# Normalised attention heads turned by transposing DMA transfers in an encoder step on eight cores

### What is the reference?

```python
# fox_attention: per head, P = softmax(q.k * scale + Fq - F, masked), o = P @ v
o_attn = o_attn.transpose(0, 2, 1, 3).reshape(B, T, ATTN_DIM)
...
m = (jax.nn.sigmoid(z[..., OFF_GA:OFF_GC]) * o_attn
     + jax.nn.sigmoid(z[..., OFF_GC:IN_COLS]) * o_conv)
x = x + gt2[:, None, :] * (m @ w_out)
```

### What was edited?

The 40 groups of transposes on TensorE (32 of four, 8 of one, 136 in all) go; SyncE issues one transposing DMA transfer for each group, from OB into one of two new buffers OT, which lie in a free part of the residual's memory. The PSUM bank is no longer taken. `gate_out` reads OT in place of PSUM and stands five steps behind the transfer in the plan, where it stood one step behind the transposes. A `fin` that writes OB again waits for the transfer that read it, and a transfer waits for the `gate_out` that read its OT. The residual's last three blocks are asked back a little later in the plan, behind the last transfer, which is put two tiles earlier in the output projection.

```diff
     def transpose_out(c, tb, x_, nt_):
-        b = nxt_of("p", p_banks)
-        add("tr", c=c, tb=tb, ob=x_, nt=nt_, bank=b, free=list(emptied[b]))
-        ob_after[x_] = ("tr", c, tb)
-        held.add(b)
-        later(1, lambda: (gate_out(c, tb, b), held.discard(b)))
+        add("tr", c=c, tb=tb, ob=x_, nt=nt_, after=turned.get(x_))
+        ob_after[x_] = (c, tb)
+        later(5, lambda: gate_out(c, tb, x_))
...
-        add("gate_out", c=c, tb=tb, bank=b, first=(c, tb) not in conv_done)
+        add("gate_out", c=c, tb=tb, ob=x_, first=(c, tb) not in conv_done)
         attn_done.add((c, tb))
-        emptied[b] = [("dve", ("go", c, tb))]
+        turned[x_] = ("go", c, tb)
...
-    for tb in (2, 3, 4):
-        add("x_back", tb=tb, after=last_step[7])
...
-        if (tb, mo) == (0, 3):
+        if (tb, mo) == (0, 1):
             last_turn.pop()()
+            for t_ in (2, 3, 4):
+                add("x_back", tb=t_, after=last_step[7])
...
+        OT = [rxb(3 * CH + 17408 + 1024 * i, 512) for i in range(2)]
...
-                elif k == "tr":
-                    c, tb, b = t["c"], t["tb"], t["bank"]
-                    pe.wait_ge(dve_done, ("fin", c, tb, 1) if tb < 4 else ("sfin", c, 1))
-                    bank_free(t)
-                    pv = PB[b][:, 0:256].bitcast(BF16)
-                    for j in range(t["nt"]):
-                        ins = pe.e.transpose(pv[:, j * 128:(j + 1) * 128], OB[t["ob"]][:, j, :], ident_bf[:])
-                    ins.then_inc(*pe_done.mark(("tr", c, tb)))
...
-                    pv = PB[b][:, 0:256].bitcast(BF16)
-                    dve.wait_ge(pe_done, ("tr", c, tb))
+                    pv = OT[t["ob"]][:, :]
+                    dve.wait_ge(ob_turned[t["ob"]], (c, tb))
...
                         if t["after"] is not None:
-                            dve.wait_ge(pe_done, t["after"])
+                            dve.wait_ge(ob_turned[t["ob"]], t["after"])
...
                     if tb == 2:
-                        sp.wait_ge(pe_done, ("tr", 7, 3))
+                        sp.wait_ge(ob_turned[last_ob], (7, 3))
...
+                elif k == "tr":
+                    c, tb, x_, nt_ = t["c"], t["tb"], t["ob"], t["nt"]
+                    sp.wait_ge(dve_done, ("fin", c, tb, 1) if tb < 4 else ("sfin", c, 1))
+                    if t["after"] is not None:
+                        sp.wait_ge(dve_done, t["after"])
+                    sp.wait_ge(x_spilled[4], 0)
+                    s_.dma_start_transpose(
+                        out=OT[x_][:, 0:nt_ * 128].rearrange("p (j q) -> p j q", j=nt_),
+                        in_=OB[x_][:, 0:nt_, :].rearrange("p j f -> p (j f)")).then_inc(*ob_turned[x_].mark((c, tb)))
```

More of the change, by code:

```diff
@@ L674, in sample_steps, with gate_out @@
         return steps
+    turned = {}
     def transpose_out(c, tb, x_, nt_):
-        b = nxt_of("p", p_banks)
-        add("tr", c=c, tb=tb, ob=x_, nt=nt_, bank=b, free=list(emptied[b]))
-        ob_after[x_] = ("tr", c, tb)
-        held.add(b)
-        later(1, lambda: (gate_out(c, tb, b), held.discard(b)))
-    def gate_out(c, tb, b):
+        add("tr", c=c, tb=tb, ob=x_, nt=nt_, after=turned.get(x_))
+        ob_after[x_] = (c, tb)
+        later(5, lambda: gate_out(c, tb, x_))
+    def gate_out(c, tb, x_):
         while ("ga", c, tb) not in marks:
@@ L1105, in build_program @@
         stg_out = {i: sem("stg_%s%d_out" % i, 16) for i in STG}
+        ob_turned = [sem("ob%d_turned" % i, 16) for i in range(2)]
         y_out = sem("y_out", 16)
@@ L1109, in build_program @@
                    kc_in, vst_in, y_out, cv_out, *slot_in, *ada_in, *x_in, *lfc_in, *x_spilled, *fd_out,
-                   *row_in, *half_in, *kcrow_in, *stg_out.values()]
+                   *row_in, *half_in, *ob_turned, *kcrow_in, *stg_out.values()]
         def tensor_program(pe):
@@ L1489, in vector_program @@
             v = dve.e
+            rec_read = {}
             def own(key):
@@ L1724, in vector_program @@
                 elif k == "gate_out":
-                    c, tb, b = t["c"], t["tb"], t["bank"]
+                    c, tb = t["c"], t["tb"]
                     t0, n = TBS[tb]
-                    pv = PB[b][:, 0:256].bitcast(BF16)
-                    dve.wait_ge(pe_done, ("tr", c, tb))
+                    pv = OT[t["ob"]][:, :]
+                    dve.wait_ge(ob_turned[t["ob"]], (c, tb))
                     dve.wait_ge(act_done, ("ga", c, tb))
@@ L1751, in vector_program @@
                     dve.wait_ge(pe_done, ("V", t["n"]))
+                    if rr in rec_read:
+                        own(rec_read[rr])
+                    rec_read[rr] = ("fin", c, qb, hh)
                     v.reciprocal(out=rc, in_=ov[:, :, 64]).then_inc(*dve_done.mark(("rec", c, qb, hh)))
@@ L1765, in vector_program @@
                     dve.wait_ge(pe_done, ("V", t["n"]))
+                    if s in rec_read:
+                        own(rec_read[s])
+                    rec_read[s] = ("sfin", c, s)
                     v.reciprocal(out=rc, in_=PB[b][:, 0:132].rearrange("p (h d) -> p h d", h=2)[:, :, 64]).then_inc(
@@ L2095, in sync_program @@
                 sp.wait_ge(stg_out[i], key)
+        last_ob = [t["ob"] for t in plan if t["k"] == "tr" and (t["c"], t["tb"]) == (7, 3)][0]
         stg_last = {}
```

### Where does the old version spend its time?

How to read it: one execution, slowest core, us unless ns; L and a number is a source line. 1 busy time by engine, 2 the same in 40 slices (tenths; PEclk the granted TensorE clock), 3 DMA queues, 4 the chain that set the end, 5 groups by cost and what they waited for, 6 DMA issues and landing times.

```text
span 1846.7 us, 36310 instructions; the slowest of 8 cores (1840.9 to 1846.7 us)
## 1 busy us (share of the span) xinstructions
PE 1773.4 (96%) x13200; PEld 948.5 (51%) x13200; DVE 751.8 (41%) x1403; ACT 762.8 (41%) x1496; POOL 341.1 (18%) x576
## 2 busy tenths in 40 slices
PE   3899999999998999999999999999999999999996
PEld 1345545555454565656565665655444444544443
DVE  1353233212367455555555555554742123212254
ACT  2553100111366566665666666665751110111133
POOL 2012000111257221111211112112610000000043
PEclk9999999999999999999999999999999999999998
DMA  9804603895227231313232322333223210422022
GB/s 175 207 5 61 108 1 47 135 168 91 69 104 171 49 86 37 85 36 85 52 80 60 73 58 62 70 118 69 93 46 58 39 25 1 80 39 42 6 91 104
DMA packets 42645, 138.01 MB, mean 75 GB/s; under 512 B 5826, under 2 KB 8228, under 8 KB 39372
## 3 DMA queue, kind: packets, MB, share of 16 engines
q0 software_dynamic: 25456, 81.03, 26.5%
q1 hardware_dynamic: 17016, 54.65, 8.3%
HBM read 180.18 MB, written 36.22 MB: 117 GB/s over the span
## 4 chain that ended last, share of the span: by engine, by line
PE 90%; DMA 5%; DVE 2%; ACT 1%; issue 1%; POOL 0%; DVEq 0%; ACTq 0%; SPq 0%; POOLq 0%
PE pb L1193 33%; PE pb L1226 22%; PE pb L1215 20%; PE pb L1278 5%; PE pb L1292 4%; PE pb L1239 3%; DMA RG<-w_ada 2%; DMA RX<-xT 2%; PE pb L1274 1%; PE pb L1169 1%; DMA wsall<-w1i 1%; PE pb L1347 0%; PE pb L1314 0%; PE pb L1332 0%; DVE RX L1628 0%
## 5 line engine op out<-in xcount | busy, mean ns | idle before, releaser
L1193 PE MATMUL pb<-H,wsall 128*128 128x512 bf16 (+1 forms) x3488 | 645.3, 347 | 7.5 <-DMA wsall<-w1i 3.8
L1226 PE MATMUL pb<-H,wsall 128*128 128x512 bf16 (+1 forms) x2240 | 493.6, 347 | 7.0 <-ACT RX L1426 7.0
L1193 PEld LDWEIGHTS pb<-H,wsall 128*128 128x128 bf16 x3488 | 312.0, 98 | 338.7 <-issue 13.1
L1484 ACT ACTIVATE RG<-pb 128x512 bf16<-128x512 f32 (+3 forms) x688 | 343.7, 531 | 161.1 <-PE pb L1278 113.5
L1215 PE MATMUL pb<-RG,wsall 128*128 128x512 bf16 (+1 forms) x2080 | 387.9, 348 | 5.0 <-DVE RX L1601 2.8
L1414 ACT ACTIVATE tw<-pb 128x512 bf16<-128x512 f32 (+1 forms) x218 | 115.2, 530 | 600.3 <-PE pb L1193 592.4
L1571 DVE TENSOR_TENSOR RG<-pb,tw 128x512 bf16<-128x512 f32 (+1 forms) x218 | 132.6, 610 | 475.4 <-PE pb L1193 418.8
L1215 PEld LDWEIGHTS pb<-RG,wsall 128*128 128x128 bf16 x2080 | 186.6, 98 | 203.1 <-issue 8.3
L1226 PEld LDWEIGHTS pb<-H,wsall 128*128 128x128 bf16 x2240 | 197.4, 97 | 157.6 <-issue 12.4
L1292 PEld LDWEIGHTS pb<-RX,RG 128*128 128x128 bf16 x2176 | 140.3, 98 | 106.5 <-issue 7.0
L1278 PE MATMUL pb<-RX 68*128 68x512 bf16 (+1 forms) x570 | 189.5, 345 | 1.3 <-ACT RG L1484 1.3
(11 more groups left out here) (140 smaller groups left out, 1008.7 us busy)
## 6 DMA issues: line engine op xcount, KB each, us to landing
wsall<-w_in POOLq DMA_DIRECT2D x32, 512.0 KB, 6.4
wsall<-w_ada POOLq DMA_DIRECT2D x28, 512.0 KB, 12.3
wsall<-w1i POOLq DMA_DIRECT2D x22, 512.0 KB, 13.4
wsall<-w2i POOLq DMA_DIRECT2D x22, 512.0 KB, 9.0
RX<-xT SPq DMA_DIRECT2D x4, 2048.0 KB, 11.0
xs<-RX SPq DMA_DIRECT2D x4, 2048.0 KB, 7.0
kT<-RX SPq DMA_DIRECT2D x32, 256.0 KB, 2.1
vo<-RX SPq DMA_DIRECT2D x32, 256.0 KB, 2.4
```

The source lines that it names most:

```text
L1193: ins = mm(PB[b][:, 0:n], lhsT=v[:, a, i, :], rhs=H[:, i, t0:t0 + n], start=i == 0, stop=i == 7)
L1226: ins = mm(PB[b][:, 0:n], lhsT=v[:, t["half"], i, :], rhs=H[:, i, t0:t0 + n], start=i == 0, stop=i == 7)
L1484: actv(out=PT[t["pt"]][:, lo:hi], in_=PB[t["bank"]][:, lo:hi], func=AF.Exp).then_inc(*act_done.mark(("exp", t["n"])))
```

### How long did it take before?

| what | value |
|---|---|
| median of 3 runs | 1849.54 us |
| profiled execution: its own time | 1848.28 us |
| profiled execution: span of the slowest core | 1846.7 us |
| PE busy | 1773.4 us (96%) |
| DVE busy | 751.8 us (41%) |
| ACT busy | 762.8 us (41%) |
| POOL busy | 341.1 us (18%) |
| chain that ended last: PE | 90% |
| chain that ended last: DMA | 5% |

### Faster or slower?

Slower: a run takes 0.82% more time than it did.

The kernel with the change is slower: the ratio of its time to the time before is 1.0082, 95% interval 1.0053 to 1.0112. The two executions of it that count took 1863.97 and 1864.62 us, those of before 1848.72 to 1849.54 us; in the other runs of both kernels one die was slowed down, and they are left out of the ratio.

What follows compares the result with a forecast made beforehand. TensorE was taken to bound the mixing stage, busy 682.21 of 690.00 us. From 1849.5 us, 7.8 us saved and 3 us of waiting in the last chunk gave about 1845 us, range 1838 to 1876.

Steps and rivals of the forecast that it cites:

- What leaves TensorE: Mixing stage: removing 32 groups of four transposes and 8 single ones wins 32 x 0.23 + 8 x 0.06, 7.8 us.
- The transfer's own time: SyncE's queue: a full turning transfer of 128 KB was guessed at 2 to 7 us; the skill's figure gave 5.2 us.
- The step that failed: Last chunk: two 2048 KB returns ahead of the first transfers make VectorE wait perhaps 10 us, TensorE some 3 us.
- The distance in steps: Gate product: three plus five steps of 1 us put it about 7 us after the division; VectorE mostly finds the transfer landed.
- The order on the queue: Last chunk: two residual returns, 13.6 us each, stand ahead of the first transfers on the same queue, so VectorE waits.
- The strongest way to the other side: Turning transfers of 10 us or more: 32 products cost TensorE 1.5 us each, about 1890 us; over 2% slower had 0.20.

### Why was the prediction wrong?

The prediction was 1845 us, a little faster; the kernel became 0.82% slower, about 1864 us. The main cause is one event: at the turn to the last chunk the seventh chunk's last turning transfer (the DMA that now does the transposes) is issued 1 us behind two returns of the residual, 4 MB, and lands 15.1 us later; VectorE waits for it 13.3 us in order, and TensorE, which gets no PSUM bank, stands still for 12.6 us. With the residual asked back behind the transfers, and nothing else changed, the kernel took 0.9988 [0.9977, 0.9998] of the time before, and the stretch in which the event lies took 91.2 us in place of 104.6.

- **What leaves TensorE was sized rightly, but most of it did not reach the time.** 7.8 us were forecast, 0.98 us for a chunk. Where nothing disturbed it, a chunk went from 87.0 to 86.1 us. Over six chunks 5.9 us were due; on the mean of the cores the change got 1.5, with the residual out of the way 2.7, and with the second chunk's row loads moved behind the transfer as well 4.7 us. In the time of the slowest core those two kernels gained only some 2 us (0.9988 and 0.9986 of before).
- **The transfer's own time was about right.** The guess was 2 to 7 us; the trace has 3.0 us at the median of all 40, and at the six earlier turns of the slowest core, with only 34 KB of row loads beside it, a full transfer landed after 2.4 to 2.5 us. The Trainium skill ("VectorE: DVE Perf Modes", The three transpose paths) gave 1309 ns for 128x128, an estimate of 5.2 us for four one after the other; the trace is below that, so the four did not take four times one.
- **The step that failed: that the 4 MB cost VectorE 10 us but TensorE only some 3.** The event was named, and VectorE's wait was close (13.3 us). But TensorE lost nearly all of it, 12.6 us, and by an estimate some 2 us more in the next 4 us, at a granted clock of 0.50. The divisions that free the two banks of the weighted sums stand behind the waiting product in VectorE's list, and at this place the short sums of the running streams want a bank within 3 us. The last stretch grew by 13.0 us on the mean of the cores, where 3 were allowed. With 14.6 in place of 3 the sum gives about 1856 us. The rest up to 1864 is gain that did not come: on the slowest cores of the two profiles the first seven stretches, where 6.9 us less were due, grew by 1.3 us, with 3.6 us lost in the one that holds the second chunk's row loads.
- **The distance in steps was taken for a distance in time.** Eight steps of 1 us were to put the product 7 us behind the division. At the turn of a chunk VectorE has one other division to do: at the six earlier turns of the slowest core it came to the product 3.0 to 3.3 us after the transfer's issue, at the last turn 1.8 us. The earlier turns cost it no wait, since the transfer landed after 2.4 to 2.5 us there. Elsewhere in every earlier chunk VectorE did wait: 3.4 to 4.7 us for the running streams' transfer, which landed only after 6.3 to 8.4 us, and 0.7 to 3.7 us for the third query block's. The views list no wait of TensorE for VectorE there; its waits for ScalarE's exponentials from 600 to 1210 us came to 7.4 us, against 1.3 before, and whether the two hang together is not shown.
- **The order on the queue was the wrong reason.** It was said that the returns stand ahead on the same queue. With the returns on ScalarE's queue the transfer landed just as late, 15.6 us after its issue, and the time was 1.0059 [1.0041, 1.0077] of before. What counts is that the two are under way at once, 288 packets of 4.19 MB beside 544 packets of 0.13 MB, on the same 16 DMA engines. With the 4 MB in pieces of 512 KB on ScalarE's queue, with packets of a quarter of the size and most pieces asked for behind the transfer, it landed 10.2 to 13.7 us after its issue, where whole blocks on that queue gave 13.2 to 15.6; by what rule the engines share is not shown.
- **The strongest way to the other side was not what happened.** It had every turning transfer at 10 us or more, with 1.5 us lost at each of 32 products, and the time at 1890 us. Up to the last turn none of the slowest core's took longer than 8.4 us, 2.6 us at the median.

The Trainium skill ("Advanced Engine Details and Errata", X-Bar Transpose (TRN2)) says that transposing DMAs are as fast as regular ones. The trace can neither bear that out nor refute it at these sizes: 128 KB turned landed after 2.4 to 2.5 us at the earlier turns, and plain stores of 256 KB, twice the bytes, after 2.6 and 2.2 us at the median; how much of either is a fixed cost is not shown.

### What carries over to other kernels?

Before work goes from a busy engine to a DMA queue, look for every bulk transfer that can be under way at the same time, on any queue, and put the small transfer ahead of it; here that took away the loss, and another queue did not. Then ask what stands behind the waiting instruction on its engine: a wait of VectorE, busy for 40% of the span, cost TensorE nearly its full length (12.6 of 13.3 us), because the next PSUM bank was freed behind it. Count the distance between producer and consumer in what the waiting engine has to do there, not in steps of the plan.

### What was unexpected of the hardware?

- SyncE needs 1.2 us to issue a turning transfer (1.12 to 2.34 us over 40), where a plain store takes it 0.33 us; what follows on its list is late by that.
- A turning transfer of 128 KB was 544 packets; the 4 MB beside it were 288. The change raised SyncE's packets from 17016 to 35704, with 4.46 MB more.
- The last transfer of the kernel, issued into an otherwise idle SyncE queue beside 2 MB of weights on GpSimd's queue, landed after 13.4 us as well; there VectorE waited 2.7 us, and TensorE, deep in the output projection with its banks, shows no wait for it.
